# The feed-forward square takes one factor from PSUM, and VectorE gives the PSUM bank back

### Which function is being tuned?

```python
def squared_relu_mlp(u, w1, w2):          # u: 512 x 1024, w1: 1024 x 4096, w2: 4096 x 1024
    return jnp.square(jax.nn.relu(u @ w1)) @ w2

def second_block(x, ...):
    h = x
    for l in range(2):
        ...                               # a mixer, then attention over a memory
        u = squared_relu_mlp(rms_norm(h, g_ff_pre[l]), w_ff1[l], w_ff2[l])
        h = h + rms_norm(u, g_ff_post[l])
    return h
```

### What was edited?

VectorE's square multiplies the relu copy in SBUF with the pre-activation still in PSUM, where it had multiplied the copy with itself. The bank is therefore in use until that product is done: TensorE's wait before a tile of `up` for a free bank goes to the semaphore of the squares (`hid_sq`) where it was that of the relus (`ff_taken`), and so does the wait of `down(0)`. ScalarE's code and the order of every engine's instructions are as they were.

```diff
 # TensorE, up(f)
                     for j in range(4):
                         n = b + FF_AT[f"u{f}"] + j
-                        feature_tile(n, slot_of(n), j % 2, f0 + 4 * f + j, taken=ff_taken)
+                        feature_tile(n, slot_of(n), j % 2, f0 + 4 * f + j, taken=hid_sq)
 # TensorE, down(f)
                     if f == 0:
-                        pe.wait_ge(ff_taken, f0 + 4)
+                        pe.wait_ge(hid_sq, f0 + 4)
 # VectorE, hid(f, j)
                     dve.wait_ge(ff_taken, f0 + 4 * f + j + 1)
-                    v.tensor_tensor(hidden(f)[:, j, :], hs(j), hs(j), ALU.mult).then_inc(hid_sq, 1)
+                    v.tensor_tensor(hidden(f)[:, j, :], hs(j), PS[:, j if f == 0 else j % 2, :], ALU.mult).then_inc(hid_sq, 1)
```

### What does the profiler show before the change?

The page is one execution under the profiler, slowest core; times in us unless marked ns, Lnnn a source line. Parts: engine busy times, 40 slices in busy tenths (PEclk is TensorE's granted clock), DMA queues, the critical chain, the costliest instruction groups (busy, mean ns, idle before and its releaser), DMA issues.

```text
span 2382.8 us, 39157 instructions
## 1 busy us (share of the span) xinstructions
PE 2316.8 (97%) x13090; PEld 1909.1 (80%) x13090; DVE 1494.7 (63%) x2492; ACT 1175.1 (49%) x2534; POOL 1195.2 (50%) x834
## 2 busy tenths in 40 slices
PE   7999999999999999999999999998999999999997
PEld 6887787787877778778888888887766898988886
DVE  5455556555567776863444778778675414778787
ACT  5333334334655555653744644444565644544443
POOL 4434344342443334433752587876412742687874
PEclk9999999999999999999999999999999999999998
DMA  5333333332432222223432233331322432242331
GB/s 189 113 99 102 93 103 106 98 98 63 137 94 89 88 72 91 84 66 98 133 115 72 89 109 103 98 115 54 97 67 85 137 102 71 89 128 85 116 96 62
DMA packets 126409, 232.81 MB, mean 98 GB/s; under 512 B 17184, under 2 KB 17312, under 8 KB 126240
## 3 DMA queue, kind: packets, MB, share of 16 engines
q1 hardware_dynamic: 123392, 220.08, 29.6%
q10 hardware_dynamic: 2848, 10.49, 1.3%
HBM read 208.48 MB, written 2.10 MB: 88 GB/s over the span
## 4 chain that ended last, share of the span: by engine, by line
PE 40%; issue 38%; POOL 16%; DVE 2%; DMA 1%; DVEq 1%; SPq 1%; ACT 0%; POOLq 0%; ACTq 0%
PE PS L575 37%; POOL wl L535 15%; POOL w L535 2%; PE PS L643 1%; PE PS L655 1%; DMA work<-work 1%; PE PS L610 1%; SPq L475 1%; DVE work L2095 0%; DVEq L1943 0%; DVE H L2062 0%; PE PS L650 0%; POOLq L532 0%; DMA raw<-tiles_dram 0%; DVE work L2107 0%
## 5 line engine op out<-in xcount | busy, mean ns | idle before, releaser
L535 POOL TENSOR_TENSOR wl<-raw,wh 128x512 fp32r<-128x512 f32 x586 | 819.9, 1423 | 1028.8 <-ACT wh L1311 569.4
L575 PE MATMUL PS<-uh,wh 128*128 128x512 f32 (+1 forms) x2056 | 757.9, 369 | 6.9 <-ACT work L1475 3.5
L575 PE MATMUL PS<-uh,wl 128*128 128x512 f32 (+1 forms) x2056 | 741.1, 360 | 0.0
L575 PE MATMUL PS<-ul,wh 128*128 128x512 f32 (+1 forms) x2056 | 740.4, 360 | 0.0
L575 PEld LDWEIGHTS PS<-uh,wh 128*128 128x128 f32 x2056 | 388.8, 189 | 86.3 <-issue 14.0
L575 PEld LDWEIGHTS PS<-uh,wl 128*128 128x128 f32 x2056 | 388.8, 189 | 60.1
L575 PEld LDWEIGHTS PS<-ul,wh 128*128 128x128 f32 x2056 | 389.3, 189 | 54.9 <-issue 0.5
L1311 ACT ACTIVATE wh<-raw 128x512 fp32r<-128x512 f32 x396 | 230.2, 624 | 168.4 <-PE PS L575 113.8
L575 PE MATMUL PS<-wh,forms 128*128 128x512 f32 x784 | 245.2, 394 | 12.0 <-issue 12.0
L1475 ACT ACTIVATE work<-PS 128x512 f32<-128x512 f32 (+1 forms) x152 | 87.1, 573 | 327.6 <-PE PS L575 259.4
L535 POOL TENSOR_TENSOR wl<-diagonals,wh 128x512 fp32r<-128x512 f32 x128 | 187.2, 1492 | 45.6 <-ACT wh L1311 45.6
(11 more groups left out here) (269 smaller groups left out, 3455.3 us busy)
## 6 DMA issues: line engine op xcount, KB each, us to landing
raw<-tiles_dram SPq DMA_DIRECT2D x618, 256.0 KB, 2.9
diagonals<-tiles_dram SPq DMA_DIRECT2D x128, 256.0 KB, 3.1
work<-work SPq DMA_DIRECT2D x296, 64.0 KB, 2.0
gB<-post_dram ACTq DMA_DIRECT2D x8, 512.0 KB, 3.7
H<-x_dram SPq DMA_DIRECT2D x4, 512.0 KB, 6.7
H<-x_dram ACTq DMA_DIRECT2D x4, 512.0 KB, 5.7
work<-mem_dram ACTq DMA_DIRECT2D x2, 1024.0 KB, 6.5
out_dram<-H ACTq DMA_DIRECT2D x4, 512.0 KB, 2.6
```

What stands on the lines that cost most here:

```text
L535: nc.gpsimd.tensor_tensor(w_of(wl, slot)[:, hc], src[:, hc], w_of(wh, slot)[:, hc].bitcast(F32), ALU.subtract).then_inc(lo_ready, 1)
L575: last = nc.tensor.matmul(out, a, b, start=start and m == 0, stop=stop and m == 2, skip_group_check=goes_on)
```

### How long did it take before?

| what | value |
|---|---|
| median of three runs | 2382.16 us |
| the profiled execution, its own time | 2384.59 us |
| its span in the trace | 2382.8 us |
| TensorE busy | 2316.8 us (97%) |
| VectorE busy | 1494.7 us (63%) |
| ScalarE busy | 1175.1 us (49%) |
| GpSimd busy | 1195.2 us (50%) |
| ScalarE's relu (L1836), 64 of them | min 574, median 598, max 601 ns |
| VectorE's square (L2631), 64 of them | min 691, median 1610, max 1794 ns |
| first and last square start at | 1340.9 and 2326.7 us |

### Did it help?

Slower: a run takes 1.2% more time than it did.

The changed kernel took 2409.9 us, the median of four runs (2408.5 to 2415.47), against 2382.3 us before: a ratio of 1.0121, 95% interval 1.0109 to 1.0133, 27.6 us slower. The profiled execution took 2408.5 us with a span of 2406.7 us; the one of before had 2382.8 us, so the spans differ by 23.9 us. The granted clock of TensorE was 0.992 in both.

What follows compares the result with a forecast made beforehand. The prediction took TensorE to bound the feed-forward, without slack. Waits of 15 us in steady blocks and 5 us in block 1 of each layer summed to 20 to 21 us, giving 2403 us, range 2395 to 2416.

Steps and rivals of the forecast that it cites:

- the steady blocks: Feed-forward, six blocks in each of two layers: TensorE waits before tiles 2 and 3, 1.25 us per block, 15 us.
- block 1: First waiting block of each layer: second square ends at 1367.8, tile 3 is 2.6 us late; twice makes 5 us.
- TensorE has no slack, so whatever holds it up adds to the end: Feed-forward: over 420 us TensorE waits 0.5 us for weights and never for a bank, so any delay lengthens the kernel.
- The square takes 0.65 us with a PSUM operand: VectorE's square of 512 columns: estimated 0.65 us with one operand in PSUM, against 1.78 us with both in SBUF.
- Tile 2 is 0.95 us late: Steady block: the first square ends at 1442.2 us, tile 2 was to begin at about 1441.3, so it is 0.95 us late.
- the prediction's own way to the other side: GpSimd's weight-splitting shifts, VectorE operations ahead of the first squares run short, waits vanish: 2382 us; chance of the same 0.05.
- The second square starts 1.1 us earlier, so tile 3 slips 0.25 us more: Steady block: the second square ends at 1447.9 us, tile 3 is due at 1447.65, so it slips 0.25 us more.
- the square was not slow beside GpSimd: Other outcome: the square keeps its 1.78 us beside GpSimd, a block loses 3.5 us, time about 2432 us; no separate chance.
- The relief for GpSimd is off the path: Feed-forward: shorter squares relieve GpSimd, but that is off the path; no gain was counted.

### Why was the prediction right, and where its terms were off?

The main cause: TensorE, which had no idle time between the first and the last tile of `up`, now waits twice in each of blocks 1 to 7 for a PSUM bank, because the square that gives the bank back stands behind other work in VectorE's fixed order. The trace shows 28 such waits, and the spacing of the tiles puts their cost at 0.94 + 0.77 us in each of 12 blocks and 1.42 + 0.77 us in each of the two others, 24.9 us of the 27.6 measured. A second, small cause adds 1.55 us: after the last tile of each layer TensorE stands, by the times of the rows until VectorE has done five additions with both operands in SBUF, and these took 11.06 us where they had taken 10.39 and 10.18. Without a bank to wait for (tiles 2 and 3 in banks 4 and 5) the kernel took 2383.76 us, and with both squares put earlier in VectorE's order 2383.47 us, against 2382.33 us for the kernel before.

- The prediction was 2403 us within 2395 to 2416, for a loss of 20 to 21 us. It measured 2409.9 us. Direction and mechanism held; the sum was too small by about 7 us. Term by term, from the 20.2 us that the steps add up to: the steady blocks were short by 5.5 us (1.25 for 1.71 us, 12 times), block 1 was over by 0.8, the additions behind the last tile (1.55 us) had no term, and 1.2 us stay unplaced.
- "TensorE has no slack, so whatever holds it up adds to the end": held. The window read for it, 1350 to 1770 us, is longer than the blocks and holds other waits behind them (6.1 us with no releaser, 2.9 us for VectorE) that the prediction does not name; within the blocks, 1340 to 1625 and 2050 to 2330 us, the trace before shows no wait of TensorE at all. With only the second square of each block put before three subtractions in VectorE's order, its wait vanished and the time fell from 2409.9 to 2398.66 us, 11.2 us for 14 waits of 0.77 us (10.8 us).
- "The square takes 0.65 us with a PSUM operand": held. All 64 took 672 to 691 ns, where two SBUF operands had given a median of 1610 and up to 1794; the one at 1443.44 took 0.68 us while GpSimd was at work (1441.62 to 1444.65). The Trainium skill, page "SBUF — State Buffer", section "Who interferes with whom", says that a VectorE instruction with two SBUF inputs contends with a GpSimd instruction that reads SBUF, and one with at most one does not. The traces agree. This softened the loss: with the bank still returned by the square but both factors in SBUF the kernel took 2419.58 us, 9.7 us more than the changed one.
- "Tile 2 is 0.95 us late": measured 0.94, partly by luck. The wait that the matmul row shows is 0.64 us. To it come 0.3 us, where the sum had 0.05 us for the hand-overs of both waits: the matmul before the wait started at 1443.14, so the next was due 0.23 us later, at 1443.37; it started at 1444.17, and the one behind it 0.34 us later in place of 0.23. That is 0.80 + 0.11 = 0.91 us of lost pace for 0.64 us of idle time. In turn the square came about 0.26 us earlier against the relu of tile 1 than before (0.13 us ahead of it, where it had been 0.13 us behind), since the first addition of rows in VectorE's chain ahead of it took 1.24 us where it had taken 1.50. That is, in small, the prediction's own way to the other side: other VectorE operations running shorter.
- "The second square starts 1.1 us earlier, so tile 3 slips 0.25 us more": this step failed, 0.77 us were measured, and it is the mis-sized term. The distance from the first square's start to the second's shrank only from 6.83 to 6.22 us. The first square gave back 1.1 us and the weight-tile subtraction behind it 0.6 (2.31 to 1.70), but the two low-part subtractions after that took 3.30 us where they had taken 2.20. All of these read two operands in SBUF, and they now meet GpSimd at other moments: the two subtractions (1445.83 to 1449.13) ran beside GpSimd's pair (1444.77 to 1448.59) almost throughout, where before (1445.63 to 1447.83) they had it beside them only until 1446.68. Tiles 2 and 3 write the two banks that are waited for. Since they each start 0.05 us after their square ends, tile 3 loses what the distance between the ends of the squares is over a tile's time: 1450.33 - 1444.12 = 6.21, less 5.44, is 0.77 us. The forecast had moved one duration and kept its neighbours', which gives a distance of 5.70 and a loss of 0.26. Over 12 blocks this term is short by 6 us.
- Block 1 of each layer was put at 2.6 us and lost 2.2: the same changes of neighbours, and in addition a third low-part subtraction that had taken 1.79 us took 0.68.
- Of the two other outcomes that it named, the waits did not vanish by a shift of GpSimd's work (2382 us), and the square was not slow beside GpSimd (2432 us).
- "The relief for GpSimd is off the path": held in that it bought nothing. With short squares and no waits the kernel was no faster than before: ratios 1.0010 (1.0000 to 1.0020) and 1.0003 (0.9993 to 1.0013). But the timing of VectorE against GpSimd is on the path once per layer: the five additions behind the last tile took 11.06 or 11.07 us in all five kernels with another wait or another square, and TensorE stood 6.78 or 6.79 us there where it had stood 6.11 and 5.90. The two kernels without bank waits lost 1.4 and 1.1 us, which agrees with it within their intervals (0 to 4.8, and -1.7 to 3.1 us).

Open: spacings and additions give 26.4 us, the two profiled spans 23.9, and the medians 27.6. The profiled execution before was 2.3 us above its kernel's median and the one after 1.4 us below its own, which accounts for the spans. The 1.2 us between 26.4 and the medians lie within the interval (26 to 32 us) and are not placed in any row. There is one trace of each kernel, and outside the blocks these differ among themselves: between the two feed-forwards (last relu of one to first of the other) they show 433.0 to 437.0 us.

### What carries over to other kernels?

When the release of a buffer moves from one engine to another, compare the moment of the new release, in the new engine's instruction order, with the moment the saturated engine needs the buffer; the durations of the two instructions matter less (27.6 us for the late return, 9.7 us for the square's longer duration on top). An engine that is busy 63% of the time can still be late at each hand-over, and then a move of one instruction in its order, or a spare bank, is worth more than a shorter instruction. When one operation on VectorE gets shorter or leaves SBUF, re-lay its neighbours against GpSimd too, since their durations change with the phase: five additions that VectorE did behind the last tile grew by 0.67 and 0.88 us though nobody had touched them, and TensorE waited for them.

### What did the runs show of the hardware that was not expected?

- A wait of TensorE costs about 0.3 us more than the idle time of its matmul row. 28 waits showed 16.4 us of matmul idle, 28.3 us of weight-load idle, and 24.9 us of lost pace; with the second square moved forward, 14 waits showed 9.8 us of matmul idle and 14.1 us of lost pace. After a wait the weight load and its matmul have the same start (1444.17), the first matmul's record is 0.50 us long in place of 0.39, and the overlap with the matmul before it is lost. In the kernel in which the square returns the bank but reads SBUF alone, tile 3 started at 1452.74 where 1452.37 + 0.23 = 1452.60 was due; no idle is recorded there, since the last record ends at 1452.76, and still its relu came 5.75 us after the one before (1452.80 to 1458.55), 0.31 us over the pace, of which the late start is 0.14 us and the gap of 0.34 us to the next matmul (1453.08) 0.11 us. The Trainium skill, page "TensorE: Matmul & The Clock Gate", section "Step-by-step: what each phase is for", says that weight loads are pulled ahead of matmuls in flight. The rows agree for the steady pace (a load at 1444.28 during the matmul of 1444.17, for the matmul of 1444.51), and show that none was pulled ahead across these waits, which the program has before the load.
- The same subtraction on VectorE (128x512, both operands in SBUF) took 0.69 us or 1.78 us within 3 us of time (1441.13 and 1441.74 in the trace after), the long one as GpSimd began its pair of operations at 1441.62.
- A late TensorE gives GpSimd idle time (3.66 us before 1453.99 in that same kernel). The second square fell into it and took 0.68 us, where it had taken 1.79 in the kernel before with GpSimd at work beside it: part of the delay pays itself back.
